# The experts' weight places of a two-layer kernel begin at a multiple of 512 bytes of SBUF

## The chip, the cores and the metric

The kernel runs on one core of a Trainium2 chip. The metric is the device time of one execution in microseconds (us), the lower the better. Times are medians of several executions; the traces come from one profiled execution.

## What is computed

Two transformer layers over 512 tokens of width 1024, all in float32. The first layer has a hybrid mixer (attention and gated linear attention) and a mixture of experts; the second has a pooling and RWKV mixer. What matters here are the experts: 32 of them, four for each token, each with 8 MB of up weights and 4 MB of down weights.

```python
def moe_ffn(h, router_w, router_b, w_gate_up, b_gate_up, w_down, b_down):
    logits = (xt @ router_w + router_b).astype(jnp.float32)
    top_v, top_i = lax.top_k(logits, TOP_K)          # TOP_K = 4 of N_EXPERTS = 32
    gates = jax.nn.softmax(top_v, axis=-1)
    ...
    def expert_block(args):
        idx, e = args
        xb = xpad[idx]
        gu = xb @ w_gate_up[e] + b_gate_up[e]        # 1024 -> 2048
        x_glu = jnp.minimum(gu[:, ::2], SWIGLU_LIMIT)
        x_lin = jnp.clip(gu[:, 1::2], -SWIGLU_LIMIT, SWIGLU_LIMIT)
        act = x_glu * jax.nn.sigmoid(SWIGLU_ALPHA * x_glu) * (x_lin + 1.0)
        return act @ w_down[e] + b_down[e]           # 1024 -> 1024
```

## The kernel before

The program runs in stages, one behind the other: the front (projections, router, lists of rows), the experts (`stage_experts`), the second layer. In the profiled execution the experts' matrix work runs from about 351 us to 1397 us.

**The experts.** Work goes in units of up to 32 rows of one expert. A unit reads twelve chunks of weights, eight of the up projection and four of the down projection. A chunk is `[128, 2048]` float32, 1 MB, which is 8192 bytes for each of the 128 partitions, and lies in one of 23 places of the tile `staging` (`STAGED = 23`, `CHUNK = 2048`). SyncE issues one DMA for each of the 384 chunks (line 1721), in the order of the experts, as soon as the chunk that held the place before has been used for the last time. An expert with more rows than one unit holds keeps its places for several units, and its DMAs are not repeated.

Of a chunk's four quarters TensorE reads one straight from `staging` (lines 1826 and 1849). VectorE copies two to `ring` (line 1954), ScalarE copies one (line 1883); `ring` has three slots of 6144 bytes for each partition. SyncE's own count (`arrived`, line 1703) tells VectorE and ScalarE that a chunk has landed. GpSimd gathers a unit's rows of activations and scatters its results.

**Where the tiles lie.** SBUF is given out as a stack. Each tile begins where the one before it ends, rounded up to 32 bytes. `persistent` and `routing` allocate the tiles that live longest, up to `y_rows`. `early_weights` takes `nc.sbuf_base` as the start of `staging`; the first chunks land there while the front is still at work, and front tiles such as `proj`, `w_out` and `hT` lie in the same bytes before that. `stage_experts` allocates a tile `places` over the same range, then `ring`, `bias`, `quarter`, `pick`, `rows_landing`, `rows`, `rowsT`, `glu`, `hiddenT`, `rows_leaving` and `gsum`. All sizes ahead of `ring` are such that `staging`, every place in it, `ring` and every slot of it begin at the same remainder by 512: 320 bytes (`staging` begins at byte 10560 of each partition, `ring` at 198976). The other tiles of the experts just named begin at remainder 320, too. The second layer allocates again from the end of `persistent`.

Of the kernel before, what the change touches and what calls it, by code (L numbers as in the profile page):

```python
# [22 lines left out]
P = 128  # L23
# [21 lines left out]
ENDS = 2 * P  # L45
TABLE = ENDS + NE + LINE

CHUNK = 2048
CHUNKS = 12
EARLY = 10  # L50
# [4 lines left out]
AHEAD = 4  # L55
PART = CHUNK // QUARTERS
WHOLE_NUMBERS = float(2 ** 23)
# [172 lines left out]
def routing(k, scope):  # L230

    k.top = k.sb("top", [P, NT, 8], at=scope)
    k.onehot = k.sb("onehot", [P, NT, TOPK, NE], at=scope)
    k.lists = k.sb("lists", [P, 2, CODES], I16, at=scope)
    k.lane = k.sb("unit_lane", [P, P], at=scope)
    k.row_base = k.sb("row_base", [P, LINE], at=scope)
    k.table = k.sb("table", [1, TABLE], I32, at=scope)
    k.slot = k.eps[:, LINE // 2:].bitcast(I32)
    k.y = k.sb("y_rows", [P, D // QUARTERS], at=scope)
    k.first_in = k.sem("first_rows_in")  # L240
    k.slot_ready = k.sem("slot_ready")
    k.slot_seen = k.sem("slot_seen")
# [13 lines left out]
def early_weights(k, weights):  # L256
# [3 lines left out]
    k.sb("first_places", [P, NT * D_IN + KT * D], at=weights)  # L260
    k.staging = k.nc.alloc_sbuf_tensor_at("staging", [P, STAGED * CHUNK], F32, offset=start)
    k.early = k.staging[:, 0:NT * D_IN + KT * D]
    k.under_w_out = start + 4 * NT * D_IN
    k.w_out = k.early[:, NT * D_IN:].rearrange("p (k n) -> p k n", k=KT)
    k.raw_in = [k.sem(f"raw_in{m}") for m in range(STAGED)]
    k.early_slab = lambda m: k.early[:, m * CHUNK:(m + 1) * CHUNK]

# [1342 lines left out]
def stage_experts(k):  # L1610

    nc, d = k.nc, k.d
    with ExitStack() as ctx:
        sb = lambda n, s, dt=F32: k.sb(n, s, dt, at=ctx)
        sem = k.stage_semaphores(ctx)
        sb("places", [P, STAGED * CHUNK])
        staging = k.staging
        ring = sb("ring", [P, RING, CHUNK - PART])
        bias = sb("bias", [P, 2, PART], F32R)
# [58 lines left out]
        def staged(i, e, c, first, size):  # L1678
            at = (e * CHUNKS + c) % STAGED * CHUNK + first
            return staging[:, bass.ds(at, size)]  # L1680
# [1468 lines left out]
def build(nc, dram):  # L3149
    with ExitStack() as ctx:  # L3150
        k = Core(nc, ctx, dram)
        persistent(k)
        with ExitStack() as routed:
            routing(k, routed)
            with ExitStack() as weights:
                early_weights(k, weights)
                with ExitStack() as front:
                    stage_front(k, front)
                    mixers(k, front)
                    stage_router(k, front)  # L3160
            stage_experts(k)
        k.sq = k.sb("sq_back", [P, NSQ - 1, P])
        k.x = k.sb("x_back", [P, NT, D])
        k.gate2 = k.sb("gate2_back", [P, D])
        stage_second(k)
        stage_rwkv(k)
# [61 lines left out]
```

## Time and profile before

| | |
|---|---|
| median of 3 runs | 1800.49 us (1799.53 to 1801.64) |
| the profiled execution: time | 1799.96 us |
| its span, first to last instruction | 1798.1 us |
| TensorE busy | 1641.4 us, 91% |
| VectorE busy | 1184.5 us, 66% |
| ScalarE busy | 976.2 us, 54% |
| moved by DMA | 508.08 MB, 402.65 MB of it experts' weights (384 DMAs of 1,048,576 bytes) |

The span is what the rows show. A digit row gives tenths of 40 equal slices, 45 us each. The DMA share of a stretch is the mean share of time in which the 16 DMA engines had a packet recorded; where packets overlap in the records it is above 1. GB/s is what they moved.

### The profile page before, as it was taken

What the parts mean: (1) busy time and instruction counts of PE and PEld (TensorE: products, weight loads), DVE (VectorE), ACT (ScalarE), POOL (GpSimd) and SP (SyncE); (2) the same over time, 40 slices, a digit from 0 to 9 for tenths busy, and PEclk for the clock granted to TensorE, in tenths of its full rate; (3) what the DMA queues carried; (4) which work ended last, traced back from release to release, by engine and by line L of the source; (5) the groups of instructions that cost most, each with busy time, mean ns of one, the idle gap of its engine ahead of it and who ended that gap; (6) DMA issues with size and microseconds to landing.
All of it is one profiled execution on the core that took longest, in us unless ns stands there. A gap on an engine that the chain in (4) does not pass through costs nothing. (4 is left out here: it accounts for less than half of the span.)

```text
span 1798.1 us, 54187 instructions
## 1 busy us (share of the span) xinstructions
PE 1641.4 (91%) x16495; PEld 853.2 (47%) x16496; DVE 1184.5 (66%) x1932; ACT 976.2 (54%) x1749; POOL 387.7 (22%) x533
## 2 busy tenths in 40 slices
PE   6999889799899999989988899999887679998897
PEld 3888655534344444433323344344331257877853
DVE  5795445677677777767756677777663555954664
ACT  4425532277577777757755677677563334524411
POOL 0000000133233333323322233333230000720000
PEclk9999999899899999989988999999896779999999
DMA  9881233569979999993999999999999732311101
GB/s 341 281 285 60 96 125 145 202 254 420 420 325 392 419 418 420 419 420 155 379 419 420 420 404 419 419 420 403 419 419 414 295 92 79 85 36 51 62 2 47
DMA packets 122000, 508.08 MB, mean 283 GB/s; under 512 B 13523, under 2 KB 42296, under 8 KB 72645
## 3 DMA queue, kind: packets, MB, share of 16 engines
q1 hardware_dynamic: 113380, 488.14, 68.1%
q0 software_dynamic: 8256, 18.46, 2.7%
q8 instruction: 48, 0.79, 0.2%
q10 hardware_dynamic: 290, 0.48, 0.1%
q14 instruction: 26, 0.21, 0.0%
HBM read 494.74 MB, written 16.78 MB: 284 GB/s over the span
## 5 line engine op out<-in xcount | busy, mean ns | idle before, releaser
L1954 DVE COPY ring<-staging 128x1024 f32 (+1 forms) x962 | 663.3, 705 | 299.6 <-SPq L1703 106.4
L1883 ACT ACTIVATE ring<-staging 128x512 f32 (+1 forms) x962 | 596.0, 630 | 343.4 <-PE banks L1826 140.3
L1826 PE MATMUL banks<-staging,rowsT 128*32 (+1 forms) x1280 | 606.1, 619 | 58.5 <-DVE ring L1954 56.2
L1826 PE MATMUL banks<-ring,rowsT 128*32 128x512 f32 x3840 | 608.5, 620 | 0.0
L1826 PEld LDWEIGHTS banks<-staging,rowsT 128*32 128x32 f32 x1280 | 128.9, 110 | 463.1 <-issue 450.2
L1849 PE MATMUL banks<-ring,hiddenT 128*32 128x256 f32 x3840 | 302.6, 389 | 0.0
L1849 PE MATMUL banks<-staging,hiddenT 128*32 x1280 | 301.1, 389 | 1.5 <-ACT ring L1883 1.5
L1849 PEld LDWEIGHTS banks<-staging,hiddenT 128*32 128x32 f32 x1280 | 137.3, 112 | 166.5 <-issue 83.0
L1849 PEld LDWEIGHTS banks<-ring,hiddenT 128*32 128x32 f32 x3840 | 152.9, 112 | 0.0
L1826 PEld LDWEIGHTS banks<-ring,rowsT 128*32 128x32 f32 x3840 | 143.8, 110 | 0.0
L2305 PE MATMUL banks<-h3T,w_in_hi 128*128 128x512 f32 x400 | 129.6, 405 | 1.4 <-DVE h3T L2478 1.4
L649 PE MATMUL banks<-w_in_hi,hT 128*128 128x512 f32 (+2 forms) x448 | 130.0, 371 | 0.0
L1762 POOL COPY rows_leaving<-y_rows 128x256 f32<-128x256 f32 x79 | 39.5, 500 | 416.4 <-ACT y_rows L1906 416.4
L250 POOL DMA_INDIRECT rows_landing<-h_rows,eps x81 | 93.6, 1155 | 71.5 <-POOL eps L247 63.9
L1745 POOL DMA_INDIRECT expert_rows<-rows_leaving,eps x79 | 86.2, 1091 | 72.5 <-POOL eps L1742 64.7
L649 PEld LDWEIGHTS banks<-w_in_hi,hT 128*128 128x128 f32 x448 | 80.3, 188 | 15.3 <-issue 2.8
L2305 PEld LDWEIGHTS banks<-h3T,w_in_hi 128*128 128x128 f32 x400 | 76.1, 191 | 23.1 <-issue 4.1
L649 PE MATMUL banks<-w_in_lo,hT 128*128 128x512 f32 (+2 forms) x224 | 80.6, 360 | 0.0
L2305 PE MATMUL banks<-h3T,w_in_lo 128*128 128x512 f32 x200 | 78.9, 395 | 0.0
L247 POOL CAST eps<-lists 128x1 int32 (+1 forms) x83 | 38.4, 463 | 163.0 <-DVE lists L1599 88.8
L2451 DVE TENSOR_TENSOR w_in_lo<-stage,w_in_hi 128x1024 fp32r<-128x1024 f32 x25 | 35.0, 1405 | 52.4 <-ACT w_in_hi L2338 52.4
L1346 PE MATMUL banks<-staging,catT 128*128 128x512 f32 x128 | 58.5, 610 | 2.3 <-PEq L205 2.3
(430 smaller groups left out, 1943.6 us busy)
## 6 DMA issues: line engine op xcount, KB each, us to landing
staging<-in_w_gate_up SPq DMA_DIRECT2D x256, 1024.0 KB
staging<-in_w_down SPq DMA_DIRECT2D x128, 1024.0 KB
stage<-in_w_mod SPq DMA_DIRECT2D x22, 1024.0 KB, 5.5
stage<-in_w_in SPq DMA_DIRECT2D x25, 512.0 KB, 4.0
stage<-in_w_in SPq DMA_DIRECT2D x10, 1024.0 KB, 7.5
mixer<-expert_rows SPq DMA_DIRECT2D x6, 1024.0 KB, 10.9
x<-in_x SPq DMA_DIRECT2D x2, 2048.0 KB, 9.2
staging<-in_w_out SPq DMA_DIRECT2D x1, 4096.0 KB, 15.4
```

Of the source, the lines that this page charges most:

```text
L247: pool.tensor_copy(k.slot[:, at:at + 1], k.lists[:, TOKENS, code]).then_inc(k.slot_ready, 1)
L250: pool.indirect_dma_start(out=out[:], out_offset=None, in_=k.d["h2"].rearrange("t (c n) -> (t c) n", c=QUARTERS), in_offset=bass.IndirectO ...
L649: mm = pe.matmul(k.bank(4 + t)[:, 0:w], hT[:, a, q, tt], b[:, n, :], start=(q == 0 and a == 0 and b is hi), stop=(q == KT - 1 and a == 1))
L1346: mm = pe.matmul(k.pp[1 + t % 2][:, n * 512:(n + 1) * 512], turned[:, q, t * P:(t + 1) * P], k.w_out[:, q, n * 512:(n + 1) * 512], start=( ...
L1745: pool.indirect_dma_start(out=d["expert_rows"].rearrange("r (c n) -> (r c) n", c=QUARTERS), out_offset=bass.IndirectOffsetOnAxis(ap=k.slot ...
L1762: pool.tensor_copy(leaving[:], y[:]).then_inc(y_free, 1)
L1826: mm = pe.matmul(k.bank(0)[c * SLOTS:(c + 1) * SLOTS, :], rowsT[:, q % 2, row], w, start=first and q == 0, stop=not first and q == KT - 1, ...
L1849: mm = pe.matmul(k.bank(4)[c * SLOTS:(c + 1) * SLOTS, 0:GLU], hT[:, b, m * SLOTS:(m + 1) * SLOTS], w, start=(m == 0 and b == 0), stop=(m = ...
L1883: act.activation(ring[:, pos % RING, BY_ACT], staged(i, e, pos, 3 * PART, PART), ACT.Copy).then_inc(act_filled, 1)
L1954: dve.tensor_copy(ring[:, pos % RING, BY_DVE], staged(i, e, pos, PART, 2 * PART)).then_inc(dve_filled, 1)
L2305: mm = pe.matmul(k.bank(n % 4), w[:, n % NW, q, :], hT[:, b, q, :], start=(q == 0 and a == 0), stop=(q == KT - 1 and a == 2))
L2451: dve.tensor_tensor(w_lo[:, n % NW], stage[:, n % 3], w_hi[:, n % NW].bitcast(F32), ALU.subtract).then_inc(w_ready, 1)
```

## The change

```diff
+PLACE_START = 512
 CHUNK = 2048
 CHUNKS = 12
 EARLY = 10
@@ def routing(k, scope):
     k.y = k.sb("y_rows", [P, D // QUARTERS], at=scope)
+    if k.nc.sbuf_base % PLACE_START:
+        k.sb("before_places", [P, (PLACE_START - k.nc.sbuf_base % PLACE_START) // 4], at=scope)
     k.first_in = k.sem("first_rows_in")
```

Behind `y_rows` the stack stands at byte 10560, which is 320 above a multiple of 512. The new tile `before_places` takes the 192 bytes up to 10752 and is never read or written. It lives as long as the routing tiles, so everything that the front and the experts allocate above it begins 192 bytes higher: `staging` at 10752 and `ring` at 199168, both multiples of 512, and with them every place, every slot and the experts' other tiles named above. The front's tiles move from one remainder to another, for instance `stage` from 128 to 320, `x` and `log_count` from 64 to 256. The tiles below (`ident`, `eps`, `lists`, `table`, `y_rows` and their neighbours) and those of the second layer stay. The last tile of the experts now ends at byte 228992.

Each engine's instructions, their order, shapes and waits are the same in both programs; the addresses differ, and the lines of the code from `CHUNK` on stand one lower and those behind `routing`'s new lines three lower.

## Rows read from the trace of the kernel before

**Rows 1.** The page's head: span, busy time of engines, slices of the span.

```profile
span 1798.1 us, 54187 instructions
PE 1641.4 (91%) x16495; PEld 853.2 (47%) x16496; DVE 1184.5 (66%) x1932; ACT 976.2 (54%) x1749; POOL 387.7 (22%) x533
...
DMA  9881233569979999993999999999999732311101
```

**Rows 2.** Busy time by stretch: length, engines (instructions), TensorE's granted clock, DMA share, GB/s.

```profile
450.00:500.00 50.00, 45.08 (x458) 16.05 (x454) 32.22 (x54) 30.61 (x56) 15.86 (x22) 0.90 0.97 400
550.00:600.00 50.00, 50.00 (x570) 20.50 (x566) 39.10 (x65) 37.43 (x69) 18.04 (x26) 1.00 1.02 420
750.00:800.00 50.00, 43.05 (x434) 15.14 (x428) 30.02 (x49) 27.99 (x51) 13.13 (x22) 0.90 1.01 419
800.00:850.00 50.00, 49.90 (x568) 19.55 (x564) 38.87 (x64) 36.83 (x68) 16.93 (x26) 1.00 0.52 214
900.00:950.00 50.00, 40.86 (x382) 13.06 (x374) 26.23 (x44) 24.91 (x47) 11.99 (x18) 0.84 1.01 419
950.00:1000.00 50.00, 45.37 (x492) 17.67 (x488) 31.69 (x53) 30.47 (x57) 13.45 (x21) 0.92 1.01 421
1000.00:1050.00 50.00, 44.24 (x486) 15.97 (x482) 33.94 (x55) 30.96 (x58) 13.64 (x22) 0.97 1.01 420
...
1150.00:1200.00 50.00, 46.30 (x512) 18.48 (x508) 34.21 (x57) 32.64 (x62) 14.52 (x22) 0.97 1.01 419
...
1250.00:1300.00 50.00, 45.06 (x478) 16.98 (x482) 31.79 (x54) 30.44 (x57) 14.22 (x20) 0.90 1.01 419
1300.00:1350.00 50.00, 45.31 (x468) 16.33 (x460) 31.01 (x51) 29.53 (x55) 16.25 (x24) 0.90 1.01 420
1350.00:1400.00 50.00, 34.20 (x296) 10.48 (x292) 21.22 (x42) 19.41 (x36) 5.97 (x11) 0.73 0.88 364
```

**Rows 3.** Who waited for whom from 860 to 1400 us: us, times, longest.

```profile
ACT ring L1883 <- SPq L1703: 85.0, 59, 6.4
DVE ring L1954 <- SPq L1703: 78.9, 53, 6.3
```

**Rows 4.** The page's DMA issues of expert weights: count and size.

```profile
staging<-in_w_gate_up SPq DMA_DIRECT2D x256, 1024.0 KB
staging<-in_w_down SPq DMA_DIRECT2D x128, 1024.0 KB
```

**Rows 5.** Two stretches of the front: rows of 4096 bytes, rows of 2048 bytes.

```profile
202.00:206.00 4.00, 3.63 (x32) 2.46 (x33) 2.01 (x6) 3.17 (x7) 0.00 (x0) 1.00 1.03 419
...
24.00:28.00 4.00, 4.00 (x13) 1.06 (x13) 2.77 (x4) 1.44 (x4) 0.00 (x0) 1.00 1.05 395
```

**Rows 6.** The DMA view from 260.3 to 260.9 us: packets by size, queue.

```profile
DMA packets 956, 0.13 MB, mean 224 GB/s; under 512 B 951, under 2 KB 951, under 8 KB 956
...
q1 hardware_dynamic: 956, 0.13, 173.6%
```

**Rows 7.** Instructions of single lines: count, duration min/median/max in ns, starts, forms.

```profile
L475 ACT ACTIVATE staging<-x x4: 1038/1039/1057, 12.0 to 15.1; 128x1024 f32<-128x1024 f32 x4
...
L2338 ACT ACTIVATE w_in_hi<-stage x25: 1047/1052/1077, 1415.6 to 1604.1; 128x1024 fp32r<-128x1024 f32 x25
...
L814 DVE TENSOR_TENSOR w_in_lo<-stage,w_in_hi x11: 2291/2293/2427, 41.6 to 167.0; 128x2048 fp32r<-128x2048 f32 x10, 128x2176 fp32r<-128x2176 f32 x1
...
L2451 DVE TENSOR_TENSOR w_in_lo<-stage,w_in_hi x25: 1217/1226/2215, 1416.7 to 1605.2; 128x1024 fp32r<-128x1024 f32 x25
```

**Rows 8.** Instructions of the experts' lines, in the same columns.

```profile
L1954 DVE COPY ring<-staging x962: 673/694/1266, 348.3 to 1395.1; 128x1024 f32 x190, 128x1024 f32<-128x1024 f32 x3
...
L1826 PE MATMUL banks<-staging,rowsT x1280: 592/592/1061, 350.9 to 1387.2; 128*32 x180, 128*32 128x512 f32 x3
```

## The prediction

> **What bounds the kernel now.** I read the slices first. The DMA row is nearly all nines from the ninth slice to the thirty-first, which is the experts' stage, while TensorE is busy for 91% of the whole span [rows 1]. Two candidates for the bound, then, and the change can act on the first of them only in so far as packets become cheaper. So I ask stretch by stretch, 50 us each, which of the two is full [rows 2]. From 550 to 600 us TensorE is busy for 50.00 of 50 us and the DMA engines move 420 GB/s: both are full. From 800 to 850 us TensorE is full and the DMAs fall to 214 GB/s: all places hold weights that are still in use, and a faster DMA would only wait longer there. In the nine others shown TensorE stands still for 4 to 16 us while the DMAs run at 419 to 421 GB/s in seven of them, 400 in the first and 364 in the last. The chain of waits gives the reason: behind 860 us VectorE waited 78.9 us in 53 places, and ScalarE 85.0 us in 59, for SyncE's note that a chunk has landed [rows 3]. Weights are late there, and what the DMA takes is what the kernel takes.
>
> The stretches in which the DMA sets the end are 450 to 500, 750 to 800, 900 to 1050, 1150 to 1200 and 1250 to about 1390 us (the last weights land ahead of 1400, where the rate has dropped to 364 GB/s): 50 + 50 + 150 + 50 + 140 = **440 us** [rows 2]. In the rest of the stage TensorE is full, and outside the stage no expert weight is moved except the first few. Some of the 440 us is TensorE's, too, since a stretch holds both; so 440 us is the most on which a price for each packet can act.
>
> **The change part by part.** No instruction is added, removed or moved, no wait is new, and nothing in any queue stands elsewhere. What is left are three things that depend on an address.
>
> *First, the weight DMAs.* They are 384 of 1 MB [rows 4], in rows of 8192 bytes, one for each partition, so 49,152 rows. At 420 GB/s, that is 26.25 bytes a nanosecond for each of 16 engines, a row takes 8192 / 26.25 = 312 ns. The question is what part of the 312 ns comes from the place's start at remainder 320 by 512, which is 64 by 256. The trace has no large row whose place begins at a multiple of 512, so I bound it. For rows of 2048 bytes, `in_w_mod` into `stage` (remainder 128), the front shows 395 GB/s [rows 5], so 2048 / 24.7 = 83.0 ns, against 2048 / 26.25 = 78.0 ns at the pace of the large rows: about 5 ns for each row beyond its bytes. Rows of 4096 bytes, `in_w_out` into `staging` (remainder 64 by 256), run at 419 GB/s [rows 5], 156.4 ns against 156.0; if both sizes pay the same for a row beyond their bytes, that is 2 x 156.4 - 312 = 0.8 ns. The two answers do not agree well, so the cost of a row is somewhere between 1 and 5 ns. The most useful row is of `in_router_w`, 128 bytes into `w_router`, which begins at byte 190208, a multiple of 256; its rows follow each other at 128 bytes, so none of them crosses a multiple of 256. There 956 packets pass in 0.6 us [rows 6], so each engine takes 0.6 x 16 / 956 = 10.0 ns for a row, of which 128 / 26.25 = 4.9 are its bytes. That leaves 5.1 ns: rows that cross no such boundary pay the same 5 ns as rows of `stage`, which cross eight or nine. What a row pays beyond its bytes does not come from where it begins. I take **0 us**.
>
> The far end of a gain would be that all of the 5 ns went: 5 / 312 = 1.6% of 440 us = 7.0 us. The far end of a loss is harder to name, since no row speaks for one; I put it at the same 5 ns for each row, now paid twice, 7.0 us again. The value that I take is the one nearest to [rows 6].
>
> A rule of the Trainium skill speaks the other way. By "DMA: Bandwidth & Descriptors", section "How a descriptor splits into AXI transactions", a transaction starts at a 256-byte boundary, and a descriptor that does not start on one fetches the bytes from the boundary below for nothing. The page says it of reads; if it held for the written side, a place at 64 by 256 would cost 64 extra bytes for each row, and the sum would be lower by the price of the first rival below. The trace does not agree as far as it can be read: 64 bytes are 2.4 ns at 26.25 bytes a nanosecond, and the comparison of 4096 with 8192 bytes leaves 0.8.
>
> *Second, the engines' own reads and writes.* `staging`, `ring`, `rowsT`, `hiddenT` and the rest go from remainder 320 to 0, the front's tiles from 64 to 256 and from 128 to 320. The trace has the same operation on tiles at different remainders. ScalarE's pass over 128x1024 takes 1039 ns reading `x` (remainder 64) and 1052 ns reading `stage2` (320) [rows 7]; in the second case it writes in another format, and the 13 ns are over 1% of an operation off the path. VectorE's subtraction over 2048 elements takes 2293 ns with `stage` and `w_in_hi` at 128, over 1024 elements 1226 ns with the later tiles at 320 [rows 7]. The difference is 1067 ns for 1024 elements, 1.042 ns each, which leaves 1226 - 1067 = 159 ns for the instruction itself: the same straight line for both remainders, with nothing left for the address. In both programs the addresses of the experts' tiles differ from each other by the same number of bytes. I take 0 us. What covers a small miss: VectorE is busy for 39.10 of 50 us where TensorE is full [rows 2], so its 65 operations there could each be 10.9 / 65 = 0.17 us slower (the fills take 694 ns [rows 8]) before they set the pace.
>
> *Third, the tiles that stay.* `table`, `lists`, `eps` and `y_rows` keep their addresses and the others move by 192 bytes against them. They are touched by short operations a few times for each unit. 0 us.
>
> **The sum.** 0 + 0 + 0 against the profiled execution's own time, 1799.96 us (a span of 1798.1 and 1.86 us around it). The median of the runs is 0.53 us above this execution, so the forecast for a median is 1800.5 us, within 0.2% of before. A change of 0.2%, 3.6 us, is about what a measurement of this kernel can tell from none.
>
> **The rivals.**
>
> *The boundary costs the bytes below it.* If each row into a place pays for 64 bytes that it doesn't use, the price is 64 / 8192 = 0.78% of a row, 2.4 ns of 312, and it goes. On 440 us that is 3.4 us: 1800.5 - 3.4 = 1797.1 us, just inside 0.2%. For it: the DMA at 420 GB/s is what the stage waits for in 440 us. Against it: rows 6, and the 0.8 ns from the 4096-byte rows, which have the same remainder by 256 [rows 5], where 2.4 ns would be needed. This is the mechanism that the page's rule would give. With a part of the 5 ns on top, up to 7.0 us, it ends as low as 1793.5.
>
> *The clock.* This one ends slower. TensorE's granted clock stands at 1.00, 2.4 GHz, where it is full, and at 0.73 to 0.97 in stretches with stalls, a mean of times at 2.4 and at 1.2 GHz; a matmul takes 592 ns at the upper level and up to 1061 ns at the lower [rows 2, 8]. If the arrival of weights shifts by a few us against the units, because packets meet otherwise, a stall can fall just ahead of a run of units in which TensorE is full. One stretch of 50 us at 0.90 in place of 1.00 then costs 5 us of TensorE's work, with no DMA time to hide it: 1805.5 us. It decides only from a shift that moves a stall across such a border, and the three runs lie within 2.1 us of each other, so the order of stalls is stable. Little speaks for it.
>
> *The change doesn't do what it says.* The start in the built program is at byte 10752 and the places' distance, 8192 bytes, keeps the rest aligned, so the effect on the address is certain. This case has the same time as the forecast: 1800.5 us.
>
> **How the numbers follow.** No change to be measured, 1800.5 us: 0.80, the case in which the change misses its aim among them. Cheaper packets: 0.13, of which 0.04 are the 3.4 us that still count as the same and 0.09 go beyond 3.6 us. Slower, by the clock or by packets that become dearer: 0.07. That gives faster 0.09, same 0.84, slower 0.07. The range takes in both ends of the unknown price of a packet as far as the rivals fill them: 1793.5 at the lower end, 1805.5 at the upper, since a loss of the whole 7.0 us has no row for it.
>
> **What would show it.** If the first step is right, the full stretches of the changed kernel still read 419 to 421 GB/s at a DMA share of 1.01. If the boundary cost anything, they would read 423 (0.78% more) or up to 427 (1.6%), VectorE's and ScalarE's waits for SyncE behind 860 us would be shorter by a few us, and the dip at 800 to 850 us would be deeper. If the second step is right, the fills keep 694 ns and the matmuls 592 ns. The clock as a cause would show as a stretch with the clock below 1.00 where the kernel before has 1.00 and TensorE full, with the GB/s unchanged. The prediction is wrong in its core if the rate in full stretches moves by more than 1% either way, or if a fill's median moves by more than 20 ns.

## The result: 14 us faster

| | before | changed |
|---|---|---|
| median of 6 runs | 1800.54 us | 1786.57 us |
| lowest to highest | 1799.53 to 1801.64 | 1782.75 to 1788.45 |
| the profiled execution: time (span) | 1799.96 us (1798.1) | 1788.07 us (1786.2) |

The ratio is 0.9921, with a 95% interval of 0.9908 to 0.9934. The forecast was no change that could be measured, with a range from 1793.5 us up; the time lies 7 us below it.

The page of the changed kernel, its head, slices and queues. The columns are those of [rows 1]; the counts of instructions and of packets are the same.

```profile
span 1786.2 us, 54187 instructions
PE 1625.2 (91%) x16495; PEld 853.8 (48%) x16496; DVE 1187.3 (66%) x1932; ACT 980.0 (55%) x1749; POOL 394.6 (22%) x533
...
DMA  9881223479979999994899999999999732211101
GB/s 342 282 282 66 96 99 161 172 294 387 426 329 386 426 426 427 426 427 177 353 427 427 427 417 416 427 426 416 427 427 404 296 93 82 84 36 51 63 2 47
```

Where the DMA engines are full, the slices read 426 to 427 GB/s. Busy time by stretch of the changed kernel, to be read against [rows 2]:

```profile
550.00:600.00 50.00, 50.00 (x582) 20.93 (x578) 38.19 (x65) 37.48 (x71) 17.91 (x25) 1.00 1.01 427
...
750.00:800.00 50.00, 44.65 (x460) 16.92 (x460) 32.72 (x54) 30.67 (x57) 14.75 (x23) 0.93 1.01 427
800.00:850.00 50.00, 49.93 (x580) 20.22 (x576) 39.50 (x65) 37.17 (x68) 18.65 (x26) 1.00 0.46 191
...
950.00:1000.00 50.00, 43.91 (x452) 15.95 (x450) 31.32 (x51) 28.81 (x53) 14.62 (x23) 0.93 1.01 427
```

427 stands where 419 to 421 stood, with the same DMA share of 1.01, and the dip at 800 to 850 us is deeper, 191 against 214 GB/s. VectorE's and ScalarE's waits for SyncE's note that a chunk has landed, from 860 to 1400 us, are shorter by 8 us each than in [rows 3]:

```profile
ACT ring L1886 <- SPq L1706: 77.5, 58, 7.5
DVE ring L1957 <- SPq L1706: 70.3, 47, 7.4
```

Those are the signs that the prediction named for "the boundary costs something", at its far end of 1.6%. The instructions of the engines have not changed (lines stand three higher than in [rows 8]):

```profile
L1957 DVE COPY ring<-staging x962: 674/694/1258, 350.4 to 1385.1; 128x1024 f32 x190, 128x1024 f32<-128x1024 f32 x3
...
L1829 PE MATMUL banks<-staging,rowsT x1280: 592/592/1061, 353.0 to 1376.6; 128*32 x180, 128*32 128x512 f32 x3
```

The fills' median is 694 ns and the matmuls' 592 ns, as before. The first fill starts 2.1 us later (350.4 against 348.3) and the last 10.0 us earlier (1385.1 against 1395.1). So in this pair of executions the experts' stage gained 12.1 us, the front lost 2.1, and behind the stage another 1.9 were gained, which makes the 11.9 us between the two spans. TensorE's busy time fell by 16.2 us with the same instructions, and its mean granted clock went from 0.953 to 0.963; what the clock is worth here is taken up below.

### The profile page after: what moved, and what is told of

Read it like the earlier page. It is cut to its first block and busy times, and to the rows that moved or that the text cites. A ratio compares the mean times of both kernels' runs of the same rounds, so it can differ in the third digit from the quotient of the medians.

```text
span 1786.2 us, 54187 instructions
## 1 busy us (share of the span) xinstructions
PE 1625.2 (91%) x16495; PEld 853.8 (48%) x16496; DVE 1187.3 (66%) x1932; ACT 980.0 (55%) x1749; POOL 394.6 (22%) x533
## 5 line engine op out<-in xcount | busy, mean ns | idle before, releaser
L1829 PE MATMUL banks<-staging,rowsT 128*32 (+1 forms) x1280 | 594.4, 611 | 59.1 <-DVE ring L1957 57.3
L1829 PE MATMUL banks<-ring,rowsT 128*32 128x512 f32 x3840 | 596.4, 611 | 0.0
L652 PEld LDWEIGHTS banks<-w_in_hi,hT 128*128 128x128 f32 x448 | 80.3, 188 | 15.3 <-issue 2.8
```

Source lines behind the costliest of these rows:

```text
L652: mm = pe.matmul(k.bank(4 + t)[:, 0:w], hT[:, a, q, tt], b[:, n, :], start=(q == 0 and a == 0 and b is hi), stop=(q == KT - 1 and a == 1))
L1829: mm = pe.matmul(k.bank(0)[c * SLOTS:(c + 1) * SLOTS, :], rowsT[:, q % 2, row], w, start=first and q == 0, stop=not first and q == KT - 1, ...
```

## Experiments

Two theories were held against each other. **A**: a DMA's row that touches SBUF off a boundary costs time by itself, whatever the engines do. **B**: the engines' reads and writes of tiles at remainder 320 hold back the DMA's. In the runs below the kernel before was measured again on the same chip; its median was 1797.6 to 1798.5 us in them, 2 to 3 us below the first session. Ratios are to these.

### A stream of DMAs and nothing else

```diff
+BLOCKS = [
+    ("load", 0, 8192, 0, False), ("load", 32, 8192, 0, False), ("load", 64, 8192, 0, False),
+    ("load", 128, 8192, 0, False), ("load", 256, 8192, 0, False), ("load", 320, 8192, 0, False),
+    ("load", 448, 8192, 0, False), ("load", 0, 8192, 0, True), ("load", 320, 8192, 0, True),
+    ("load", 0, 2048, 0, False), ("load", 320, 2048, 0, False),
+    ("load", 0, 512, 0, False), ("load", 320, 512, 0, False),
+    ("load", 0, 7680, 64, False), ("load", 64, 7680, 64, False),
+    ("store", 0, 8192, 0, False), ("store", 320, 8192, 0, False),
+]
```

> The kernel computes nothing: it streams expert weights, twelve DMAs of 1 MB at a time, into twelve places, then drains, in 17 blocks that differ in the places' start by 512 (0, 32, 64, 128, 256, 320, 448), in the bytes of a row (8192, 2048, 512), in whether copies on VectorE and ScalarE run beside it (the eighth and ninth block), in the source row's start (64 bytes off: blocks 14 and 15), and two blocks store to HBM. Theory A (a DMA's write into a place off a boundary costs time by itself): the blocks at 0 read 427 GB/s, the block at 320 reads 420 with and without copies beside it, and the other starts show which boundary counts: with 256 the one at 256 reads 427 and 32, 64, 128, 448 read 420; with 512 the one at 256 reads 420 too; with 64 the ones at 64, 128, 256, 320 and 448 all read 427, which the change's result speaks against. Theory B (the engines' reads and writes hold back the DMA's): all blocks without copies read 427 and only the ninth reads 420.

Busy time by stretch of this run, one stretch inside each block, in the order of the list. There is no TensorE column; the last three numbers are again the clock, the DMA share and GB/s.

```profile
5.00:28.00 23.00, 0.00 (x0) 0.00 (x0) 0.00 (x0) 1.00 1.01 426
37.00:60.00 23.00, 0.00 (x0) 0.00 (x0) 0.00 (x0) 1.00 1.01 422
69.00:92.00 23.00, 0.00 (x0) 0.00 (x0) 0.00 (x0) 1.00 1.02 425
101.00:124.00 23.00, 0.00 (x0) 0.00 (x0) 0.00 (x0) 1.00 1.01 425
134.00:156.00 22.00, 0.00 (x0) 0.00 (x0) 0.00 (x0) 1.00 1.01 426
166.00:188.00 22.00, 0.00 (x0) 0.00 (x0) 0.00 (x0) 1.00 1.01 424
198.00:220.00 22.00, 0.00 (x0) 0.00 (x0) 0.00 (x0) 1.00 1.01 423
230.00:252.00 22.00, 20.98 (x31) 20.96 (x34) 0.00 (x0) 1.00 1.01 427
262.00:285.00 23.00, 20.92 (x31) 21.17 (x34) 0.00 (x0) 1.00 1.01 424
295.00:320.00 25.00, 0.00 (x0) 0.00 (x0) 0.00 (x0) 1.00 1.05 408
328.00:355.00 27.00, 0.00 (x0) 0.00 (x0) 0.00 (x0) 1.00 1.05 388
363.00:395.00 32.00, 0.00 (x0) 0.00 (x0) 0.00 (x0) 1.00 1.15 346
403.00:440.00 37.00, 0.00 (x0) 0.00 (x0) 0.00 (x0) 1.00 1.17 290
448.00:470.00 22.00, 0.00 (x0) 0.00 (x0) 0.00 (x0) 1.00 1.01 426
478.00:500.00 22.00, 0.00 (x0) 0.00 (x0) 0.00 (x0) 1.00 1.01 422
508.00:532.00 24.00, 0.00 (x0) 0.00 (x0) 0.00 (x0) 1.00 1.01 428
540.00:563.00 23.00, 0.00 (x0) 0.00 (x0) 0.00 (x0) 1.00 1.02 421
```

With nothing computed the start matters, so the price does not need theory B. Busy VectorE and ScalarE (eighth and ninth line) add nothing to it, but their own tiles lie at multiples of 512 in both blocks; whether engines that work on tiles at remainder 320 add something is left to the runs on `ring`. With rows of 2048 bytes the start is worth 408 against 388 GB/s, with rows of 512 bytes 346 against 290, so the shorter the row, the more. Stores from SBUF pay as well, 428 against 421. The two blocks of rows of 7680 bytes tell which end of the transfer counts: reading DRAM from 64 bytes behind the start of a row of the weights and writing at remainder 0 still gives 426, and only the write at remainder 64 lowers it to 422. With rows of 8192 bytes the difference is smaller than in the kernel, 426 against 424 at 320, and the small starts scatter (422 to 425), so this run alone doesn't name the boundary.

### Longer streams

```diff
+BLOCKS = [(0, 60, 0), (320, 60, 0), (0, 60, 5), (320, 60, 5), (0, 60, 2), (320, 60, 2)]
```

> Only DMAs of expert weights, nothing computed: six blocks of 60 DMAs of 1 MB, places at remainder 0 and 320 by 512 in turn, with up to 24, up to 5 and up to 2 DMAs in flight. The short stream read 426 against 424 GB/s where the kernel reads 427 against 420. If the difference grows with the length of a stream, or depends on how many DMAs wait, the blocks at 320 read 420 to 421 here in the first or second pair; if it needs the kernel's other traffic (gathers, engines), all three stay at 424 to 425.

Busy time by stretch, one inside each block:

```profile
10.00:140.00 130.00, 0.00 (x0) 1.00 1.01 428
170.00:290.00 120.00, 0.00 (x0) 1.00 1.01 422
330.00:460.00 130.00, 0.00 (x0) 1.00 0.99 415
500.00:620.00 120.00, 0.00 (x0) 1.00 0.99 406
660.00:780.00 120.00, 0.00 (x0) 1.00 0.81 298
820.00:940.00 120.00, 0.00 (x0) 1.00 1.00 411
```

With many DMAs waiting a long stream shows 428 against 422, 1.4%, near the kernel's 1.6% without any of its other traffic. The short blocks had shown less because the price sets in late. This is the short stream's block at 320 in two stretches, early and late:

```profile
166.00:174.00 8.00, 0.00 (x0) 0.00 (x0) 0.00 (x0) 1.00 1.01 428
176.00:188.00 12.00, 0.00 (x0) 0.00 (x0) 0.00 (x0) 1.00 1.01 421
```

The packet records in the traces, which hold the time of each single row on its engine, say the same. Of this block's rows from 169 to 175 us, 309 of 310 took 309 ns; from 177 to 190 us 57 of 670 did, and the mean was 313.6. In the long stream at remainder 0 (10 to 140 us) each of 6784 rows took 309 ns; at 320 (170 to 290 us) 457 of 6181 did, 3130 took 312 ns, 1186 took 319, and the mean was 313.6. So a start off the boundary is not one fixed price: some rows pay nothing, most of the others 3 to 10 ns, and about the first 10 us of the block pay almost nothing.

The last pair of the long stream is odd: with two DMAs in flight the aligned stream is the slower one, at a DMA share of 0.81. The share says that the engines stood idle for part of the time; why only in that block isn't known.

### Places or ring

```diff
         sb("places", [P, STAGED * CHUNK])
         staging = k.staging
+        sb("before_ring", [P, 320 // 4])
         ring = sb("ring", [P, RING, CHUNK - PART])
```

> The changed kernel with 320 bytes left free ahead of ring: the places begin at a multiple of 512, ring and the experts' other tiles at remainder 320 as before. Theory A: all of the gain stays, ratio 0.992, 427 GB/s in full stretches. Theory B: no gain, ratio 1.000, 420 GB/s. Both in part: between them.

Measured: 1787.02 us (4 runs), ratio 0.9937 (0.9920 to 0.9953), 426 to 427 GB/s. The places alone carry nearly all of the gain.

The opposite, the kernel before with `192 // 4` in the same line:

> The kernel before with 192 bytes left free ahead of ring: the places and all tiles of the front stay at remainder 320, ring and the experts' other tiles begin at multiples of 512. Theory A: ratio 1.000, 420 GB/s. Theory B: ratio 0.992, 427 GB/s.

Measured: 1794.48 us (10 runs), ratio 0.9977 (0.9967 to 0.9987). Neither theory had said that. A 4 us gain with the places at 320; full stretches read 421 GB/s in place of 419 to 420. Two more runs split what had been moved together.

```diff
         y = k.y
+        sb("before_landing", [P, 192 // 4])
         landing = sb("rows_landing", [P, D // QUARTERS])
```

> The kernel before with 192 bytes left free ahead of rows_landing: places and ring stay at remainder 320, the tiles that GpSimd's gathers land in and its scatters leave from (rows_landing, rows, rows_leaving) begin at multiples of 512. Moving ring and all tiles behind it gave 4 us. If that came from the gathers' and scatters' rows, which are DMAs too (18.46 MB, recorded as some 4,400 packets of 4096 bytes: 5 ns x 4,400 / 16 = 1.4 us; were the price paid for each row of 1024 bytes, 5.6 us), this run is 1.4 to 5.6 us faster than before, ratio 0.997 to 0.999. If it came from ring or was chance: 1.000.

Measured: 1796.53 us (12 runs), ratio 0.9987 (0.9976 to 0.9998). The next run has `before_ring` with 192 bytes and `before_landing` with 320:

> The kernel before with ring, bias, quarter and pick at multiples of 512 and the gathers' tiles, the places and the front as before, at remainder 320. If the address of a tile matters to DMAs alone: ratio 1.000. If VectorE's and ScalarE's writes into ring or TensorE's reads of it are cheaper at a multiple of 512: 0.998, and a median of the fills below 694 ns.

Measured: 1799.47 us (12 runs), ratio 1.0005 (0.9993 to 1.0017). The stretch from 600 to 650 us of the two, gathers' tiles first, ring second:

```profile
600.00:650.00 50.00, 50.00 (x572) 20.23 (x568) 39.50 (x66) 37.59 (x69) 19.33 (x27) 1.00 1.01 422
```

```profile
600.00:650.00 50.00, 50.00 (x572) 20.17 (x568) 39.04 (x65) 37.46 (x69) 19.08 (x27) 1.00 1.01 420
```

Ring's address shows no effect, and the long stream alone shows nearly the kernel's difference in rate, so nothing is left for theory B to explain. The gathers' and scatters' rows are DMA rows, too, run on the same 16 engines, and their tiles at a multiple of 512 bring 1.9 us and 2 GB/s as long as the places are at 320; the interval of the ratio ends at 0.9998, so the time alone shows this barely. With the places on the boundary the same tiles bring nothing that can be seen: with them at 320, 1787.02 us and 426 to 427 GB/s in the first run of this section, and with them at 0, 1786.97 us and the same rates. Nor is it mainly their own rows that got cheaper. From 550 to 750 us there are about 840 of 4096 bytes, against 9,800 of the weights, and it is the weights' rows whose mean went from 314.8 ns (before) to 313.2 in the run with the gathers' tiles moved and 313.3 with ring moved as well. Why ring with them measured 4 us rather than 2 isn't settled; runs of these kernels spread over 7 to 10 us.

### Which boundary

```diff
-    if k.nc.sbuf_base % PLACE_START:
-        k.sb("before_places", [P, (PLACE_START - k.nc.sbuf_base % PLACE_START) // 4], at=scope)
+    k.sb("before_places", [P, 448 // 4], at=scope)
```

> 448 bytes ahead of the places in place of 192: everything above begins 256 bytes higher than in the changed kernel, at remainder 256 by 512. If the boundary that counts is 512 bytes: ratio 1.000 to before, 420 GB/s. If it is 256 or less: 0.992, 427 GB/s.

Measured: 1788.08 us (4 runs), ratio 0.9940 (0.9917 to 0.9963). The same with 64 in place of 448:

> 64 bytes ahead of the places in place of 192: the places and everything above begin at remainder 384 by 512, 128 by 256. Theory A with a boundary of 256 bytes (the starts at 0 and at 256 by 512 gained alike): ratio 1.000 to before, 420 GB/s in full stretches. If 128 bytes are enough: ratio 0.993, 427 GB/s.

Measured: 1797.36 us (10 runs), ratio 0.9995 (0.9982 to 1.0007). The two at 600 to 650 us, start at 256 and start at 384 by 512:

```profile
600.00:650.00 50.00, 50.00 (x576) 20.17 (x568) 39.08 (x64) 37.37 (x69) 19.21 (x27) 1.00 1.01 427
```

```profile
600.00:650.00 50.00, 49.86 (x572) 19.91 (x568) 40.01 (x65) 37.34 (x68) 20.02 (x26) 1.00 1.01 420
```

A multiple of 256 is enough, a multiple of 128 is not. The change moves the front's tiles as well, by 192 bytes, and these two runs move them by 448 and 64. In no trace is this seen in the time at which the experts begin: their first unit comes between 361.7 and 365.9 us in the four traces with places on the boundary (changed twice, places alone, start at 256), and between 362.3 and 366.1 in the five with places of 8192-byte rows off it.

### Once for a row, or once for each block of bytes

```diff
-                    sp.dma_start(staging[:, m % STAGED * CHUNK:(m % STAGED + 1) * CHUNK],
+                    sp.dma_start(halves(staging[:, m % STAGED * CHUNK:(m % STAGED + 1) * CHUNK]),
...
-            0, 1, 2, 3, 5, 4).reshape(NE * KT * P, CHUNK),
+            0, 1, 2, 3, 5, 4).reshape(NE * KT * P, 2, CHUNK // 2).transpose(1, 0, 2),
```

> The kernel before with the weights laid out in DRAM so that each chunk's DMA writes two rows of 4096 bytes per partition in place of one of 8192, at the same addresses, remainder 320 by 512. To be read against the next run, which has the same at remainder 0. If the price of a start off the boundary is paid once for each row (about 5 ns), it is now paid twice: this run is slower than before, and the distance to the next run is twice the 12 us between before and after, 22 to 28 us.

> The changed kernel with the same rows of 4096 bytes, places at a multiple of 512. Price paid for each row: 22 to 28 us faster than the run with the same rows at 320. Price in proportion to the bytes (each 256-byte block that is written pays): the distance stays at 12 to 14 us.

Measured: 1819.05 us (4 runs) at 320 and 1798.04 us (10 runs) at 0. The stretch from 700 to 750 us, 320 first:

```profile
700.00:750.00 50.00, 50.00 (x584) 20.52 (x580) 39.28 (x66) 37.37 (x69) 18.79 (x26) 1.00 1.03 409
```

```profile
700.00:750.00 50.00, 50.00 (x590) 21.11 (x582) 38.88 (x65) 38.07 (x71) 17.56 (x25) 1.00 1.03 421
```

The distance is 21.0 us, where rows of 8192 bytes gave 11 to 14: it goes with the number of rows and not with their bytes. It falls 1 us short of the 22 to 28 expected. The rates say it more exactly. A row's time on one engine is 16 x bytes / rate:

| bytes of a row | from | aligned | off | difference |
|---|---|---|---|---|
| 8192 | the kernels, 427 and 420 GB/s | 307.0 ns | 312.1 ns | 5.1 ns |
| 4096 | this pair, 421 and 408 GB/s (full slices at 320) | 155.7 | 160.6 | 4.9 |
| 2048 | the short stream, 408 and 388 GB/s | 80.3 | 84.5 | 4.2 |
| 512 | the short stream, 346 and 290 GB/s | 23.7 | 28.2 | 4.5 |

The aligned column is a straight line: 307.0 - 155.7 = 151.3 ns for 4096 bytes, 27.07 bytes a nanosecond, and 155.7 - 151.3 = 4.4 ns for the row itself. In the mean of a long stretch a row off the boundary pays 4 to 5 ns more, whether it is long or short. The rates are rounded to whole GB/s, which leaves 0.4 ns either way for each time of the first line; the long stream, 428 and 422, gives 4.4 ns there.

### All large targets of DMAs

```diff
+def start_at(k, place, name, at=None):
+
+    past = (k.nc.sbuf_base - place) % PLACE_START
+    if past:
+        k.sb(f"before_{name}", [P, (PLACE_START - past) // 4], at=at)
...
     k.gate_e = k.sb("gate_e", [P, NT, NE])
+    start_at(k, 0, "top")
...
+        start_at(k, 0, "stage", ctx)
         stage = sb("stage", [P, 3, KT * WIDE])
...
+        start_at(k, 0, "h2", ctx)
         h2 = sb("h2", [P, NT, D])
```

> The changed kernel with the other large targets and sources of DMAs brought to multiples of 512 or 256 too: stage, x, log_count, gain, h2 in the front, mixer, x_back, stage2, known and product in the second layer. The front loads about 17,800 rows of 2048 bytes; at 4.2 ns for each that is 4.7 us of DMA time, part of it in the first 100 us where TensorE waits for weights; the second layer has some 3,000 rows of 4096 bytes behind 1404 us, 1 us. If a row's start costs there what it costs in the places: 1 to 5 us faster than the changed kernel. The 26,500 rows of 512 bytes behind 1440 us lie beside full TensorE work and bring nothing.

> The changed kernel itself, beside the others on the same chip, as the measure for the run with all tiles moved: 1786 to 1788 us, 11 to 14 us under before.

Measured: all tiles 1783.97 us (5 runs, 1782.73 to 1785.61), ratio 0.9927 (0.9914 to 0.9940); the changed kernel beside it 1786.97 us (6 runs, 1783.43 to 1789.81), ratio 0.9936 (0.9922 to 0.9949). The medians are 3.0 us apart in the direction expected, but the intervals overlap, so the gain isn't shown. The first 100 us, all tiles and then the changed kernel:

```profile
0.00:100.00 100.00, 84.80 (x403) 61.70 (x405) 69.44 (x95) 45.72 (x67) 5.01 (x8) 1.00 0.86 308
```

```profile
0.00:100.00 100.00, 85.22 (x400) 61.12 (x402) 68.19 (x93) 45.21 (x67) 5.01 (x8) 1.00 0.86 303
```

At the same DMA share the front moves 308 in place of 303 GB/s. Its rows of 2048 bytes do pay less: in the first 100 us 11,945 of 12,662 took 84 ns on their engine, the time of every such row of the short stream at 0, and 8,732 of 12,456 in the changed kernel. This is the version with the lowest median.

## Why the prediction was wrong

**The price of a row: the step that failed.** The prediction put the start of a row at 0 us; the runs show 4 to 5 ns for each of the weights' rows, 5.1 ns of 312.1 in this kernel. "I take 0 us" rested on two readings. The first compared `w_router`'s rows of 128 bytes, which cross no multiple of 256 and were read to pay 5.1 ns beyond their bytes, with the rows of `stage`, off the boundary, which were read to pay 5 ns as well. These were measured with the wrong ruler: 26.25 bytes a nanosecond as the pace of bytes is 8192 / 312, the full time of a row that was itself off the boundary. With the pace of the table, 27.07, the same rows read otherwise: 8192 bytes take 302.6 ns, so the weights' rows in [rows 2] paid 312.1 - 302.6 = 9.5 ns; the 2048-byte rows of [rows 5] paid 83.0 - 75.7 = 7.3 ns; the 128-byte rows of [rows 6] paid 10.0 - 4.7 = 5.3 ns. The last number is near the 4.4 ns of an aligned row, though it comes from 0.6 us, and every second of these rows starts 128 bytes past a multiple of 256.

The second reading was sound as a calculation, the difference of two sizes, 2 x 156.4 - 312 = 0.8 ns, but its rows of 4096 bytes came from the start of a stream, where the price was only setting in. With the pace of the table they paid 156.4 - 151.3 = 5.1 ns, little more than an aligned row. In that transfer 573 of the 596 rows from 198 to 204 us took 159 ns, as aligned rows of this size do, and 40 of the 206 from 204 to 206 us; in the stretch of [rows 5], 202 to 206 us, 230 of 409. Aligned rows need 2 x 155.7 - 307.0 = 4.4 ns by the same calculation, rows off the boundary in long stretches 2 x 160.6 - 312.1 = 9.1. The same four microseconds of the changed kernel, where all 414 rows took 159 ns:

```profile
202.00:206.00 4.00, 3.62 (x32) 2.46 (x33) 2.02 (x6) 3.18 (x7) 0.00 (x0) 1.00 1.03 424
```

**The rule of the Trainium skill.** I had weighed the section "How a descriptor splits into AXI transactions" of the Trainium skill's page "DMA: Bandwidth & Descriptors" as a price of 64 bytes, 2.4 ns, for the written side. Its boundary of 256 bytes is the one that the runs show. Its mechanism isn't: the page gives the price to a read that starts off the boundary, and reading DRAM 64 bytes off cost nothing, 426 GB/s in the stream. A store reads SBUF, and there 428 and 421 GB/s make 5.1 ns for each row, twice the 2.4 ns of 64 bytes. The price is also not that of the bytes below the start: with 64 bytes below (before) and with 128 (the run at remainder 384) the kernel reads the same 420 GB/s.

**The stretches that count: the second term that was mis-sized.** I put the DMA's share of the end at 440 us, the stretches in which TensorE stands still, and called this the most on which a price can act. At 1.6% that gives 7.0 us, and this was the far end of my range. The stage gave 12.1 in the first pair of traces. Individual units show where: line 1889 (1892 in the changed kernel) is ScalarE's one pass for each unit, so its count up to a time is the number of units and its last start when the last one came. Up to 810, 1160 and 1197 us, in the kernel before:

```profile
L1889 ACT ACTIVATE glu<-banks x37: 365/366/386, 363.4 to 805.8; 128x256 f32<-128x256 f32 x37
...
L1889 ACT ACTIVATE glu<-banks x64: 364/366/387, 363.4 to 1154.6; 128x256 f32<-128x256 f32 x64
...
L1889 ACT ACTIVATE glu<-banks x67: 364/366/387, 363.4 to 1195.8; 128x256 f32<-128x256 f32 x67
```

And in the changed kernel:

```profile
L1892 ACT ACTIVATE glu<-banks x31: 365/366/384, 365.6 to 725.1; 128x256 f32<-128x256 f32 x31
...
L1892 ACT ACTIVATE glu<-banks x37: 364/366/384, 365.6 to 803.8; 128x256 f32<-128x256 f32 x37
...
L1892 ACT ACTIVATE glu<-banks x64: 364/366/384, 365.6 to 1149.2; 128x256 f32<-128x256 f32 x64
...
L1892 ACT ACTIVATE glu<-banks x67: 364/366/384, 365.6 to 1187.1; 128x256 f32<-128x256 f32 x67
```

The first unit is 2.2 us late, the 31st still 1.4 (it came at 723.7 before), the 37th is 2.0 us early, the 64th 5.4, the 67th 8.7. One pair of executions scatters, so the same times were read from more traces: three with the places off the boundary and about 420 GB/s (before, start at 384, ring without the gathers), and four with the places on it (changed twice, places alone, start at 256). The two with the gathers' tiles moved lie just below the first group, at 1023.2 and 1024.6 us from the first unit to the 80th.

| from unit to unit | off the boundary | on it | difference of the means |
|---|---|---|---|
| 1 to 31 | 359.5 to 362.2 us | 359.1 to 361.6 us | 0.8 us |
| 31 to 37 | 79.8 to 82.4 | 78.7 to 79.2 | 2.4 |
| 37 to 64 | 347.6 to 348.9 | 345.4 to 346.9 | 2.0 |
| 64 to 67 | 41.2 to 42.2 | 37.8 to 38.3 | 3.7 |
| 67 to 80 | 193.6 to 193.8 | 192.2 to 193.3 | 1.0 |
| 1 to 80 | 1025.4 to 1026.3 | 1014.5 to 1018.1 | 10.0 |

The stage gains 10 us, 3 more than the 440 us allow. The clearest stretch is from the 64th unit to the 67th: it is 42 us long, of which 1.6% is 0.7 us, and 3.7 are gained. So a part of what appears there was earned before. From 550 to 750 us both engines are full and nothing is seen to be earned, but a faster DMA gets ahead in the places, and TensorE's stall at 750 to 800 us is shorter, 5.4 us in all against 7.0. The reading that I draw from this is that a stretch with both full belongs to the DMA if a stall of TensorE follows before the DMA is next held up. In the kernel before such runs of the DMA can be taken as about 255 us (545 to 800), 205 (860 to 1065), 150 (1080 to 1230) and 140 (1240 to 1380): 750 us, x 1.6% = 12.0 us. This sum was made after the result and fits only roughly. It comes near 12.1 by luck, since the mean of the traces is 10.0. Its last run should give 2.2 us, and 1.0 is seen from the 67th unit on; it counts 15 us behind 1050 and 30 behind 1200 which no stall follows, and it leaves out the run that ends in the stall at 450 to 500 us. No run tests this reading by itself.

**What held.** The fills keep 694 ns and the matmuls 592 ns, and ring's address shows no effect. The clock is not the cause: the granted clock in the stretches shown with TensorE full is 1.00 in both. It has a share in the effect, since TensorE stands still less: the mean over the profiled execution is 0.953 before and 0.963 changed. Executions at the same mean clock show how little that explains: at 0.960 five of the kernel before took 1795.9 to 1798.9 us, and four with the places on the boundary (changed three times, places alone) 1783.4 to 1787.4. The first rival had the place and the sign right, with half the price and a mechanism, the bytes below the start, that the run at 384 speaks against. I gave faster by over 0.2% a chance of 0.09.

**What is open.** Why a row off a 256-byte boundary of SBUF costs 4 to 5 ns in the mean is not shown, only that it does so for loads and for stores, by the number of rows, and not for the DRAM side; nor why some such rows pay nothing and others 10 ns, or why the first 10 us of a stream are spared. The lengths of all rows that were compared are multiples of 256 bytes, so a row that starts off the boundary also ends off it and touches one more block of 256, and no run tells these three apart. The 2 us by which the front ended later in the first profiled execution of the changed kernel are scatter: the same program's second trace has its first unit at 363.3 us, and before had it at 363.4. The 2 us that the kernel gains behind the experts are not explained; from the 80th unit to the end it takes 407.7 to 408.5 us in the three traces off the boundary and 404.9 to 408.7 in the four on it.

## What to carry to other kernels

Begin every SBUF tile that many or short DMA rows are written to or read from at a multiple of 256 bytes of the partition; it costs a few hundred bytes and no instruction, and in the loads measured here it is worth 1.6% of the rate with rows of 8 KB, 5% with 2 KB and 19% with 512 bytes. When you derive the fixed cost of something from a trace, take the pace from the difference between two sizes of the same kind, never from one size that may contain the cost, and take both from stretches well inside a long stream. And do not take the stretches in which TensorE waits for the most that a faster DMA can give: here they allow 7 us at most, and the stage gained 10.

## What the runs showed that I had not expected

- DMA rows that start 64 bytes past a multiple of 256 in SBUF take 4 to 5 ns longer in the mean than rows on the boundary, which pay 4.4 ns beyond 27.07 bytes a nanosecond; with 128 bytes past it the kernel reads the same 420 GB/s. Single rows mostly pay from nothing to 10 ns, and in the short stream about the first 10 us paid almost nothing.
- Reading DRAM from 64 bytes behind the start of a row of the weights does not lower the rate (426 GB/s both ways).
- Aligned rows of 4096 bytes move as fast as unaligned ones of 8192, 421 against 420 GB/s.
- With two DMAs of 1 MB in flight the stream fell to 298 GB/s at a start of 0 and held 411 at 320, which isn't explained.
